# Summing, rounding and subtracting one weight block by halves at the 24 places where two seven-product units meet

## The chip, the cores and the metric

One NeuronCore of a Trainium2 chip runs the whole program. The metric is the device time of one execution in microseconds, and the figure before is the median of three runs. The engines are called by the names of the profile: PE is TensorE (matmuls; PEld are its weight loads), DVE is VectorE, ACT is ScalarE, POOL is GpSimd, and SP only issues transfers.

## What is computed

A decoder trunk of four layers on 256 tokens of width 1024, all in float32. Each layer is a half-weighted SwiGLU, a mixer (attention, SSD, short convolution, attention), and another half-weighted SwiGLU:

```python
def swiglu(x, w_gu, w_down):
    gate, up = jnp.split(x @ w_gu, 2, axis=-1)
    return (jax.nn.silu(gate) * up) @ w_down
...
x = x + 0.5 * swiglu(rmsnorm(x, ffn1_norm[i]), ffn1_w_gu[i], ffn1_w_down[i])
x = x + mixer_i(rmsnorm(x, mix_norm[i]))
x = x + 0.5 * swiglu(rmsnorm(x, ffn2_norm[i]), ffn2_w_gu[i], ffn2_w_down[i])
```

Here w_gu is 1024 x 5632 and w_down is 2816 x 1024. The change touches only the SwiGLU phases, of which there are eight.

## The kernel before, in words

**Split numbers.** Every weight block of 128 x 2048 numbers comes from HBM into one of six slots (three called stage, three in the arena). ACT copies it with rounding into `w_hi` (the line of `split`, L751), DVE subtracts that from the block and writes the rest into `w_lo` (L1134), and PE multiplies in three passes: w_hi by the activations' high part, w_lo by the high part, w_hi by the low part. There are three pairs of w_hi and w_lo, used in turn, so ACT may round block n only when PE has finished block n - 3 (`block_used`). Counting semaphores tie them: `hi_done` and `lo_done` count rounded and subtracted blocks.

**Seven products.** The 2816 hidden columns of a SwiGLU phase are worked in six units, `UNITS = "PSSSSH"`. The four units S compute gate and up of 512 columns as a 2 x 2 block product with seven multiplications instead of eight. The blocks of weights are B11, B12, B21, B22, and four of the seven products use sums of them: A1 = B12 + B11 (written over B11), A3, A2 and A4. The sums A1 and A4 are made on DVE (`weight_sum`, L1274) and counted by `w_summed`; A3 and A2 are made by accumulating transfers that POOL issues (`weight_sums`, L689 and L692), the first after A1's sum, the second after A1's low part. Each product is 12 matmuls of 512 columns (`product`, L1771); each block of the down projection (D0, D1, `down`, L1630) is 24.

**Order.** `ffn_order` writes the blocks of a phase out in one list, and PE, ACT and DVE each walk it. Two adjacent units S meet three times in a phase, 24 times in the program. There the list reads: ... A2, A4 of the unit before; B11 of the next; a down block D1; A1; the transposes of the hidden values; B22; D0; A3; B21; ... So A1 comes after a product and a down block.

**DVE around a meeting.** DVE's loop over i handles what block i - 1 has released, then makes the low part of block i + 2, then a weight sum if one is due. Where units meet it runs: the low part of D1; the whole sum A1 (2048 columns); `second_gate` (a partial sum of 512 columns on the arena, L1247); the partial sum and the first gated product that A4's end releases (L1247, L1243); the low part of A1; the second gated product (L1243); the low part of B22. ACT beside it: a silu (L836), the rounding of A1, a silu (L836), a copy of a product out of its bank (`part`, L840), the rounding of B22 and of D0. After A1 ends on PE, ACT copies that bank out, and B22, which accumulates into it, waits for this copy (`part_copied`).

## Time and profile before

| | us |
|---|---|
| runs of the kernel before | 2014.39, 2014.6, 2016.54 (median 2014.6) |
| profiled execution, its own time | 2014.43 |
| its span in the trace | 2012.7 |
| PE, PEld busy | 1987.9, 1686.0 |
| DVE, ACT, POOL busy | 1681.1, 1243.4, 186.5 |

The span is the trace from the first to the last instruction. A matmul of 512 columns is shown as 0.39 us long, but the next one starts about 0.227 us later; the time of a block on PE is read from the starts. In the same way DVE and ACT rows are shown longer than the distance from one start to the next.

### The profile page before, as it was taken

The numbers are of one execution on the slowest core, as the hardware profiler recorded it, in microseconds if no ns is written. First come the engines' busy times: TensorE is split into PE (matmuls) and PEld (weight loads), VectorE is DVE, ScalarE is ACT, GpSimd is POOL, SyncE is SP. The second block draws the span as 40 slices with busy tenths as digits, with TensorE's granted clock in tenths as the row PEclk, the third lists the DMA queues.
The fourth block names the chain that finished last, engine by engine and source line by source line (L and its number), as shares of the span: only waits on it lengthen the run. The fifth ranks groups of instructions, "written<-read, shape, count | busy, mean of one in ns | idle before, by whom it ended". The sixth has DMA issues, their size and how long they took to land.

```text
span 2012.7 us, 25302 instructions
## 1 busy us (share of the span) xinstructions
PE 1987.9 (99%) x10204; PEld 1686.0 (84%) x10204; DVE 1681.1 (84%) x1570; ACT 1243.4 (62%) x1318; POOL 186.5 (9%) x180
## 2 busy tenths in 40 slices
PE   8999999999999999999999999999999999999998
PEld 6888998888888899988888888988888878998887
DVE  7997568997999689969987997779988997568996
ACT  6665576565666566646666665446665665576664
POOL 1001001010000014411001010001001000001010
PEclk9999999999999999999999999999999999999999
DMA  9896535896797484368986895758986896535992
GB/s 294 273 269 212 168 105 149 273 266 216 230 270 227 156 265 127 127 230 228 279 266 167 272 260 185 213 186 230 284 259 176 267 267 216 174 105 143 276 262 104
DMA packets 250632, 436.65 MB, mean 217 GB/s; under 512 B 10924, under 2 KB 93188, under 8 KB 250004
## 3 DMA queue, kind: packets, MB, share of 16 engines
q1 hardware_dynamic: 215876, 363.39, 53.1%
q0 software_dynamic: 34496, 71.39, 19.7%
q8 instruction: 81, 1.33, 0.3%
q14 instruction: 35, 0.29, 0.0%
q10 hardware_dynamic: 144, 0.26, 0.0%
HBM read 433.92 MB, written 1.08 MB: 216 GB/s over the span
## 4 chain that ended last, share of the span: by engine, by line
PE 74%; DVE 12%; ACT 7%; issue 4%; DMA 2%; SPq 0%; DVEq 0%; POOLq 0%; POOL 0%; ACTq 0%
PE bank L1630 38%; PE bank L1771 23%; PE bank L1636 8%; DVE w_lo L1134 6%; ACT w_hi L751 6%; PE bank L1805 2%; DVE stage L1274 2%; DVE arena L1497 2%; DVE arena L1274 1%; DMA stage<-in_ffn_w_gu 1%; PE bank L1663 1%; DMA arena<-in_ffn_w_gu 1%; PE bank L1976 1%; PE bank L1948 1%; PE bank L1958 0%
## 5 line engine op out<-in xcount | busy, mean ns | idle before, releaser
L1134 DVE TENSOR_TENSOR w_lo<-stage,w_hi 128x2048 fp32r<-128x2048 f32 (+1 forms) x245 | 562.3, 2299 | 89.3 <-ACT w_hi L751 86.9
L751 ACT ACTIVATE w_hi<-stage 128x2048 fp32r<-128x2048 f32 (+1 forms) x245 | 462.9, 1893 | 222.1 <-PE bank L1630 106.3
L1134 DVE TENSOR_TENSOR w_lo<-arena,w_hi 128x2048 fp32r<-128x2048 f32 (+1 forms) x199 | 450.5, 2268 | 80.2 <-ACT w_hi L751 78.5
L751 ACT ACTIVATE w_hi<-arena 128x2048 fp32r<-128x2048 f32 (+1 forms) x199 | 376.7, 1897 | 184.9 <-PE bank L1630 87.3
L1630 PE MATMUL bank<-w_hi,mt_hi 128*128 128x512 f32 x928 | 366.8, 395 | 0.4 <-DVE mt_lo L1383 0.4
L1630 PE MATMUL bank<-w_lo,mt_hi 128*128 128x512 f32 x928 | 361.7, 390 | 0.0
L1630 PE MATMUL bank<-w_hi,mt_lo 128*128 128x512 f32 x928 | 361.0, 390 | 0.0
L1771 PE MATMUL bank<-w_hi,mt_hi 128*128 128x512 f32 x512 | 205.3, 401 | 8.0 <-DVE w_lo L1134 7.9
L1636 PE MATMUL bank<-xt_hi,w_hi 128*128 128x256 f32 x704 | 204.1, 291 | 1.2 <-DVE arena L1497 0.7
L1630 PEld LDWEIGHTS bank<-w_hi,mt_lo 128*128 128x128 f32 x928 | 174.3, 188 | 36.7
L1630 PEld LDWEIGHTS bank<-w_hi,mt_hi 128*128 128x128 f32 x928 | 174.5, 188 | 35.2 <-DVE mt_lo L1383 0.8
L1630 PEld LDWEIGHTS bank<-w_lo,mt_hi 128*128 128x128 f32 x928 | 174.6, 188 | 34.4
L1771 PE MATMUL bank<-w_lo,mt_hi 128*128 128x512 f32 x512 | 200.0, 391 | 0.0
L1771 PE MATMUL bank<-w_hi,mt_lo 128*128 128x512 f32 x512 | 200.0, 391 | 0.0
L1636 PE MATMUL bank<-xt_hi,w_lo 128*128 128x256 f32 x704 | 198.3, 283 | 0.0
L1636 PE MATMUL bank<-xt_lo,w_hi 128*128 128x256 f32 x704 | 195.6, 283 | 0.0
L1630 PE MATMUL bank<-w_hi,xt_hi 128*128 128x512 f32 x448 | 178.9, 401 | 3.6 <-ACT xt_hi L777 1.6
L1630 PE MATMUL bank<-w_lo,xt_hi 128*128 128x512 f32 x448 | 175.3, 393 | 0.0
L1630 PE MATMUL bank<-w_hi,xt_lo 128*128 128x512 f32 x448 | 152.1, 390 | 0.0
L1771 PE MATMUL bank<-w_hi,xt_hi 128*128 128x512 f32 x384 | 151.1, 393 | 0.1
L1771 PE MATMUL bank<-w_hi,xt_lo 128*128 128x512 f32 x384 | 149.8, 390 | 0.0
L1771 PE MATMUL bank<-w_lo,xt_hi 128*128 128x512 f32 x384 | 149.6, 390 | 0.0
(222 smaller groups left out, 2956.3 us busy)
## 6 DMA issues: line engine op xcount, KB each, us to landing
arena<-in_ffn_w_gu SPq DMA_DIRECT2D x82, 1024.0 KB, 5.7
stage<-in_ffn_w_gu SPq DMA_DIRECT2D x78, 1024.0 KB, 5.3
stage<-in_ffn_w_down SPq DMA_DIRECT2D x100, 512.0 KB, 5.2
arena<-in_ffn_w_down SPq DMA_DIRECT2D x76, 512.0 KB, 5.0
arena<-in_ffn_w_gu POOLq DMA_DIRECT2D x35, 1024.0 KB, 9.0
stage<-in_ffn_w_gu POOLq DMA_DIRECT2D x29, 1024.0 KB, 10.1
arena<-in_ffn_w_gu SPq DMA_DIRECT2D x20, 512.0 KB, 6.7
arena<-in_sb_w_qkv SPq DMA_DIRECT2D x16, 512.0 KB, 4.6
```

Of the source, the lines that this page charges most:

```text
L751: act.activation(w_hi[q][:, 0:c], stage[s][:, 0:c], ACT.Copy).then_inc(hi_done, 1)
L1134: dve.tensor_tensor(w_lo[q][:, 0:c], stage[s][:, 0:c], w_hi[q][:, 0:c].bitcast(F32), ALU.subtract).then_inc(lo_done, 1)
L1274: dve.tensor_tensor(to, a, b, ALU.add).then_inc(w_summed, 1)
L1497: dve.scalar_tensor_tensor(chan[:, c, i:SEQ], bank[c][:, 0:SEQ - i], par[:, t:t + 1], chan[:, c, i:SEQ], ALU.mult, ALU.add).then_inc(tap_d ...
L1630: mm = pe.matmul(out_, x_[a], w[b], start=start and (a, b) == (0, 0), stop=stop and (a, b) == (1, 0))
L1636: mm = pe.matmul(out_, w[b], x_[a], start=start and (a, b) == (0, 0), stop=stop and (a, b) == (1, 0), skip_group_check=True)
L1663: mm = pe.transpose(tb[i % 2][:, k * P:(k + 1) * P], xk, ident[:, :])
L1771: mm = pe.matmul(out_[:, :], x[a], w[b], start=start and k == 0 and (a, b) == (0, 0), stop=stop and k == 3 and (a, b) == (1, 0), skip_grou ...
L1805: mm = pe.transpose(tb[b][:, c * SEQ + h * P:c * SEQ + (h + 1) * P], hid[:, h, col:col + P], ident[:, :])
L1948: pe.matmul(z[:, 0:SEQ], kk[:, 0:P], qq, start=False, stop=True, skip_group_check=True)
L1976: pe.matmul(o[:, 0:SEQ], v(0), w[:, 0:SEQ], start=h % 2 == 0, stop=True, skip_group_check=True)
```

## The change

At each of the 24 meetings A1 is made in two halves of 1024 columns. DVE sums the first half and then the second; ACT rounds each half when it is summed; DVE makes the low part of each half when it is rounded; PE starts A1's first two matmul groups (k = 0, 1) when the first half of the low part is there, and waits for the whole block at k = 2. On DVE the partial sum of `second_gate` stands between the half sums and the half low parts, and the low parts now stand ahead of the work that A4's end releases. The first unit S of a phase, which follows unit P, keeps its whole sum. The diff:

```diff
--- before.py
+++ after.py
@@ -98,6 +98,12 @@
     return order + waiting + [(u, f"D{j}") for j in range(down_parts(u))], turned
 
 
+def junctions_to(f, u):
+
+    return f * sum(adjacent(v) for v in range(len(UNITS))) + sum(adjacent(v) for v in range(u + 1))
+
+
+HALF = (slice(0, 1024), slice(1024, 2048))
 FFN_ORDER, TURNED_AFTER = ffn_order()
 N_UNITS, N_SUMS = len(UNITS), UNITS.count("S")
 HOME = {"A1": "B11", "A2": "B11", "A3": "B12", "A4": "B21"}
@@ -429,6 +435,7 @@
         row_done = sem("row_done")
         xn_done, xn_act, xn_gained = sem("xn_done"), sem("xn_act"), sem("xn_gained")
         first_hi, first_lo, last_step = sem("first_hi"), sem("first_lo"), sem("last_step")
+        sum_half, hi_half, lo_half = sem("sum_half"), sem("hi_half"), sem("lo_half")
         xt_ps = sem("xt_ps")
         xg_done = sem("xg_done")
         xt_hi_done = sem("xt_hi_done")
@@ -738,6 +745,13 @@
                 p = max(r for r in range(n_phases) if base[r] <= n)
                 u, name = FFN_ORDER[n - base[p]] if PHASES[p][0] == "ffn" else (0, None)
                 sums = sums_before(nth("ffn", p), u)
+                if name == "A1" and adjacent(u):
+                    act.wait_ge(block_used, n - SPLIT_SLOTS + 1)
+                    act.wait_ge(sum_half, junctions_to(nth("ffn", p), u))
+                    act.activation(w_hi[q][:, HALF[0]], stage[s][:, HALF[0]], ACT.Copy).then_inc(hi_half, 1)
+                    act.wait_ge(w_summed, len(SUM_STEP) * sums + SUM_STEP[name])
+                    act.activation(w_hi[q][:, HALF[1]], stage[s][:, HALF[1]], ACT.Copy).then_inc(hi_done, 1)
+                    return
                 if name in SUM_STEP:
                     act.wait_ge(w_summed, len(SUM_STEP) * sums + SUM_STEP[name])
                 elif name == "A2":
@@ -1273,6 +1287,26 @@
                         to, a, b = w("B21"), w("B21"), w("B11")
                     dve.tensor_tensor(to, a, b, ALU.add).then_inc(w_summed, 1)
 
+                def weight_sum_by_halves(u):
+
+                    w = lambda b: stage[home[p, u, b][0]]
+                    dve.wait_ge(lo_done, b0 + FFN_ORDER.index((u, "B11")) + 1)
+                    dve.wait_ge(stage_in[home[p, u, "B12"][0]], home[p, u, "B12"][1])
+                    dve.tensor_tensor(w("B11")[:, HALF[0]], w("B12")[:, HALF[0]], w("B11")[:, HALF[0]],
+                                      ALU.add).then_inc(sum_half, 1)
+                    dve.tensor_tensor(w("B11")[:, HALF[1]], w("B12")[:, HALF[1]], w("B11")[:, HALF[1]],
+                                      ALU.add).then_inc(w_summed, 1)
+
+                def split_by_halves(u, n):
+
+                    s, q = slot_of[n], n % SPLIT_SLOTS
+                    dve.wait_ge(hi_half, junctions_to(f, u))
+                    dve.tensor_tensor(w_lo[q][:, HALF[0]], stage[s][:, HALF[0]], w_hi[q][:, HALF[0]].bitcast(F32),
+                                      ALU.subtract).then_inc(lo_half, 1)
+                    dve.wait_ge(hi_done, n + 1)
+                    dve.tensor_tensor(w_lo[q][:, HALF[1]], stage[s][:, HALF[1]], w_hi[q][:, HALF[1]].bitcast(F32),
+                                      ALU.subtract).then_inc(lo_done, 1)
+
                 def x_sums():
                     for i, (a, b, op) in enumerate(((xg[:, 1, :], xg[:, 3, :], ALU.subtract),
                                                     (x_sum[:, 0, :], xg[:, 0, :], ALU.subtract),
@@ -1329,13 +1363,16 @@
                         released(*FFN_ORDER[i - 1], i - 1)
                     if i == 1 and N_SUMS:
                         x_sums()
-                    if i + 2 <= len(FFN_ORDER) and (i == 0 or FFN_ORDER[i - 1] != (N_UNITS - 1, "A2")):
+                    if i + 2 < len(FFN_ORDER) and FFN_ORDER[i + 2][1] == "A1" and adjacent(FFN_ORDER[i + 2][0]):
+                        pass
+                    elif i + 2 <= len(FFN_ORDER) and (i == 0 or FFN_ORDER[i - 1] != (N_UNITS - 1, "A2")):
                         split(b0 + i + 2)
                     if i + 1 < len(FFN_ORDER):
                         u, name = FFN_ORDER[i + 1]
                         if name == "B11" and adjacent(u):
-                            weight_sum(u, "A1")
+                            weight_sum_by_halves(u)
                             second_gate(u - 1)
+                            split_by_halves(u, b0 + i + 3)
                         elif i >= 1 and FFN_ORDER[i - 1][1] == "A4" and adjacent(FFN_ORDER[i - 1][0] + 1):
                             hidden_summed(FFN_ORDER[i - 1][0], 1)
                     if i + 2 < len(FFN_ORDER):
@@ -1763,9 +1800,11 @@
                                               start=kh == 0 and k == 0, stop=kh == 1 and k == 3)
                     mm.then_inc(block_used, 1)
 
-                def product(n, out_, x_, start, stop):
+                def product(n, out_, x_, start, stop, whole_from=None):
 
                     for k in range(4):
+                        if k == whole_from:
+                            block_in(n)
                         x, w = x_(k), w_pair(n, 512 * k, 512)
                         for a, b in PASSES:
                             mm = pe.matmul(out_[:, :], x[a], w[b], start=start and k == 0 and (a, b) == (0, 0),
@@ -1808,7 +1847,9 @@
 
                 for i, (u, name) in enumerate(FFN_ORDER):
                     n = b0 + i
-                    if n > 0:
+                    if name == "A1" and adjacent(u):
+                        pe.wait_ge(lo_half, junctions_to(f, u))
+                    elif n > 0:
                         block_in(n)
                     if n == 0:
                         opening_block()
@@ -1830,7 +1871,7 @@
                         product(n, bank[4], x_part(0, 0), True, True)
                     elif name == "A1":
                         pe.wait_ge(xs_lo_done, 4 * (f + 1))
-                        product(n, bank[5], x_sum_part(0), True, True)
+                        product(n, bank[5], x_sum_part(0), True, True, 2 if adjacent(u) else None)
                     elif name == "B22":
                         pe.wait_ge(part_copied, 3 * sums_before(f, u) + 2)
                         product(n, bank[5], x_sum_part(3), False, True)
```

DVE, around the first meeting, the kernel before: the low part of D1, the sum of A1, `second_gate`, the partial sum and gated product that A4 releases, A1's low part, the second gated product, and the low parts of B22 and D0:

```order
L1134 TENSOR_TENSOR w_lo<-stage,w_hi 128x2048 [waits hi_done]
L1274 TENSOR_TENSOR arena<-stage,arena 128x2048 [waits stage_in0]
L1247 TENSOR_TENSOR arena<-arena 128x512 [waits part_copied,part_summed]
L1247 TENSOR_TENSOR arena<-bank,arena 128x512 [waits part_copied,block_used]
L1243 TENSOR_TENSOR arena<-arena 128x512 [waits part_summed,silu_done]
L1134 TENSOR_TENSOR w_lo<-arena,w_hi 128x2048 [waits hi_done]
L1243 TENSOR_TENSOR arena<-arena 128x512 [waits part_summed,silu_done]
L1134 TENSOR_TENSOR w_lo<-arena,w_hi 128x2048 [waits hi_done] x2
```

and changed:

```order
L1148 TENSOR_TENSOR w_lo<-stage,w_hi 128x2048 [waits hi_done]
L1295 TENSOR_TENSOR arena<-stage,arena 128x1024 [waits stage_in0,lo_done]
L1297 TENSOR_TENSOR arena<-stage,arena 128x1024
L1261 TENSOR_TENSOR arena<-arena 128x512 [waits part_copied,part_summed]
L1304 TENSOR_TENSOR w_lo<-arena,w_hi 128x1024 [waits hi_half]
L1307 TENSOR_TENSOR w_lo<-arena,w_hi 128x1024 [waits hi_done]
L1261 TENSOR_TENSOR arena<-bank,arena 128x512 [waits part_copied,block_used]
L1257 TENSOR_TENSOR arena<-arena 128x512 [waits part_summed,silu_done] x2
L1148 TENSOR_TENSOR w_lo<-arena,w_hi 128x2048 [waits hi_done] x2
```

The whole sum became two, A1's low part became two and moved ahead of the partial sum that waits for `block_used`, and the two gated products now stand together.

ACT at the same place, from the first silu to the rounding of D0, before:

```order
L836 ACTIVATE arena<-arena,rstd 128x512 [waits part_summed]
L751 ACTIVATE w_hi<-arena 128x2048 [waits block_used,w_summed]
L836 ACTIVATE arena<-arena,rstd 128x512 [waits part_summed]
L840 ACTIVATE arena<-bank 128x512 [waits block_used]
L751 ACTIVATE w_hi<-arena 128x2048 [waits block_used,stage_in5]
L751 ACTIVATE w_hi<-arena 128x2048 [waits block_used,stage_in4]
```

and changed:

```order
L850 ACTIVATE arena<-arena,rstd 128x512 [waits part_summed]
L751 ACTIVATE w_hi<-arena 128x1024 [waits sum_half,block_used]
L753 ACTIVATE w_hi<-arena 128x1024 [waits w_summed]
L850 ACTIVATE arena<-arena,rstd 128x512 [waits part_summed]
L854 ACTIVATE arena<-bank 128x512 [waits block_used]
L765 ACTIVATE w_hi<-arena 128x2048 [waits block_used,stage_in5]
L765 ACTIVATE w_hi<-arena 128x2048 [waits block_used,stage_in4]
```

The one rounding that waited for the whole sum became two, the first waiting for half the sum.

PE from the last matmul of D1 on, before:

```order
L1630 MATMUL bank<-w_hi,mt_lo 128x512
L1771 MATMUL bank<-w_hi,mt_hi 128x512 [waits xs_lo_done,lo_done]
L1771 MATMUL bank<-w_lo,mt_hi 128x512
L1771 MATMUL bank<-w_hi,mt_lo 128x512
L1771 MATMUL bank<-w_hi,mt_hi 128x512
L1771 MATMUL bank<-w_lo,mt_hi 128x512
L1771 MATMUL bank<-w_hi,mt_lo 128x512
L1771 MATMUL bank<-w_hi,mt_hi 128x512
```

and changed:

```order
L1667 MATMUL bank<-w_hi,mt_lo 128x512
L1810 MATMUL bank<-w_hi,mt_hi 128x512 [waits xs_lo_done,lo_half]
L1810 MATMUL bank<-w_lo,mt_hi 128x512
L1810 MATMUL bank<-w_hi,mt_lo 128x512
L1810 MATMUL bank<-w_hi,mt_hi 128x512
L1810 MATMUL bank<-w_lo,mt_hi 128x512
L1810 MATMUL bank<-w_hi,mt_lo 128x512
L1810 MATMUL bank<-w_hi,mt_hi 128x512 [waits lo_done]
```

No matmul moved; A1's first waits for the first half low part, and its seventh for the whole.

## Rows read from the trace of the kernel before

**Rows 1.** The page's head and part 1: busy us, share of the span, instructions
```profile
span 2012.7 us, 25302 instructions
...
PE 1987.9 (99%) x10204; PEld 1686.0 (84%) x10204; DVE 1681.1 (84%) x1570; ACT 1243.4 (62%) x1318; POOL 186.5 (9%) x180
```

**Rows 2.** Waits of TensorE: us in total, times, longest
```profile
PEld bank L1771 <- DVE w_lo L1134: 19.0, 26, 0.8
...
PE bank L1771 <- DVE w_lo L1134: 7.9, 24, 0.4
```

**Rows 3.** Timeline of PE, 59.4 to 75 us: start, us, then the instruction
```profile
59.45 0.39 PE L1771 MATMUL bank<-w_hi,xt_hi 128*128 128x512 f32 x1
...
62.16 0.45 PE L1771 MATMUL bank<-w_hi,xt_hi 128*128 128x512 f32 x1
...
64.97 0.39 PE L1630 MATMUL bank<-w_hi,mt_hi 128*128 128x512 f32 x1
...
70.19 0.39 PE L1630 MATMUL bank<-w_hi,mt_lo 128*128 128x512 f32 x1
70.91 0.50 PE L1771 MATMUL bank<-w_hi,mt_hi 128*128 128x512 f32 x1 [0.33 <-DVE w_lo L1134]
71.24 0.39 PE L1771 MATMUL bank<-w_lo,mt_hi 128*128 128x512 f32 x1
...
73.54 0.39 PE L1771 MATMUL bank<-w_hi,mt_lo 128*128 128x512 f32 x1
...
74.71 0.47 PE L1771 MATMUL bank<-w_hi,mt_hi 128*128 128x512 f32 x1
```

**Rows 4.** Timeline of PE at the last of the 24 places
```profile
1948.99 0.50 PE L1771 MATMUL bank<-w_hi,mt_hi 128*128 128x512 f32 x1 [0.32 <-DVE w_lo L1134]
```

**Rows 5.** Timeline of DVE, 64 to 77 us
```profile
64.29 2.28 DVE L1274 TENSOR_TENSOR arena<-stage,arena 128x2048 f32<-128x2048 f32 x1
66.49 0.68 DVE L1247 TENSOR_TENSOR arena<-arena 128x512 f32<-128x512 f32 x1
67.10 0.68 DVE L1247 TENSOR_TENSOR arena<-bank,arena 128x512 f32<-128x512 f32 x1
...
68.56 2.29 DVE L1134 TENSOR_TENSOR w_lo<-arena,w_hi 128x2048 fp32r<-128x2048 f32 x1 [0.18 <-ACT w_hi L751]
70.77 0.68 DVE L1243 TENSOR_TENSOR arena<-arena 128x512 f32<-128x512 f32 x1
71.46 4.50 DVE L1134 TENSOR_TENSOR w_lo<-arena,w_hi 128x2048 fp32r<-128x2048 f32 x2
75.87 1.28 DVE L1253 TENSOR_TENSOR mt_lo<-bank,mt_hi 128x512 fp32r<-128x512 f32 x2
```

**Rows 6.** Timeline of ACT, 60 to 75 us
```profile
62.02 0.72 ACT L836 ACTIVATE arena<-arena,rstd 128x512 f32<-128x512 f32 x1
66.61 1.92 ACT L751 ACTIVATE w_hi<-arena 128x2048 fp32r<-128x2048 f32 x1 [3.86 <-DVE arena L1274]
...
69.52 3.71 ACT L751 ACTIVATE w_hi<-arena 128x2048 fp32r<-128x2048 f32 x2
73.97 0.60 ACT L840 ACTIVATE arena<-bank 128x512 f32<-128x512 f32 x1 [0.74 <-PE bank L1771]
```

**Rows 7.** Groups by form, ACT's rounding of 512 columns: busy us, mean ns of one
```profile
L777 ACT ACTIVATE xt_hi<-arena 128x512 fp32r<-128x512 f32 x44 | 27.4, 628 | 44.8 <-DVE arena L1164 44.8
```

**Rows 8.** Two stretches: length, busy time of each engine, clock, DMA share, GB/s
```profile
42.00:62.00 20.00, 20.00 (x93) 16.49 (x91) 19.01 (x13) 13.41 (x10) 0.00 (x0) 1.00 0.99 300
102.61:134.30 31.69, 31.32 (x140) 25.50 (x140) 30.17 (x21) 20.91 (x17) 2.53 (x2) 1.00 0.94 265
```

**Rows 9.** Timeline of POOL, 66 to 73 us: the two accumulating transfers' issues
```profile
66.87 1.27 POOL L689 DMA_DIRECT2D stage<-in_ffn_w_gu  x1 [26.27 <-DVE arena L1274]
71.15 1.26 POOL L692 DMA_DIRECT2D arena<-in_ffn_w_gu  x1 [3.01 <-DVE w_lo L1134]
```

**Rows 10.** Timeline of DVE at 965 us: the longest wait of a weight sum
```profile
965.04 2.29 DVE L1274 TENSOR_TENSOR arena<-arena,stage 128x2048 f32<-128x2048 f32 x1 [1.21 <-DMA stage<-in_ffn_w_gu]
```

## The prediction

> **What bounds the kernel now.** I read the page's head first, then the waits, then the timelines of one meeting, engine by engine. In the head PE is busy for 1987.9 of 2012.7 us [rows 1]: whatever shortens the kernel must take time off PE, and there is little idle time to take. The waits say where a part of it lies: the product line L1771 waited for a low part on DVE 24 times, the number of meetings [rows 2]. The total in that row (7.9 us) is too small, because a matmul is shown longer than the distance to the next. So I take the starts [rows 3]. A product that waits for nothing, A4, runs from 59.45 to 62.16, 2.71 us for twelve matmuls, 0.227 apiece. The last matmul of D1 starts at 70.19 and the first of A1 at 70.91: 0.72 us instead of 0.227, **a hole of 0.49 us**. The next follows after 0.33 us, and from the first of A1 to the twelfth it is 2.63 us where 11 x 0.227 is 2.50: **0.13 us more** is lost in starting again from a standstill. Over the 24 meetings the hole is 0.49 us in the mean (0.32 at one, 0.39 at another, 0.48 to 0.53 at the rest), and the last one has the same form [rows 4].
>
> Why PE waits: the row of DVE [rows 5] has the whole sum from 64.29 to 66.57; ACT starts its rounding at 66.61 and needs 1.92 us [rows 6]; DVE's low part starts at 68.56, having idled 0.18 us for it, and ends at 70.85, just ahead of A1's 70.91. Three whole passes over 2048 columns stand in series, 2.28 + 1.92 + 2.29 us with 0.04 and 0.03 between. Nothing else holds A1: the buffer pair is free once A4 is done (PE is in B11 from 62.16), and D1 has been streaming since.
>
> **The parts of the change, and their costs.**
>
> Prices of the halves. None is in the trace; they lie between the rows of 512 and of 2048 columns. DVE: 0.68 and 2.29 us give 0.68 + 1.61/3 = 1.22 us for 1024; from start to start 0.60 (67.10 less 66.49) and 2.21 (66.49 less 64.29 is 2.20) give 1.14 [rows 5]. ACT: 0.628 us [rows 7] and 1.92 us [rows 6] give 1.06 us; its starts follow 0.11 us sooner than its ends (two roundings in 3.71 us, [rows 6]), so 0.95. Two halves on DVE thus take 2.28 us where a whole takes 2.21: 0.07 more for the sum and 0.07 for the low part, 0.14 us per meeting. On ACT it is about 0.10. The bounds of a half: no less than its share of the whole (1.10, gain nothing), no more than the whole share plus the 0.18 us that DVE idles at a handover, twice per meeting.
>
> The new schedule at the first meeting, from the same anchor (DVE free at 64.29). Half sums 64.29 to 65.51 and 65.43 to 66.65. ACT, idle since its silu at 62.02 + 0.72, rounds half one 65.55 to 66.61 and half two 66.69 to 67.75. DVE's `second_gate` runs 66.57 to 67.25; the low halves 67.17 to 68.39 and 68.31 to 69.53; neither waits, as ACT is ahead. **A1 may start at 68.39; PE comes to it at 70.19 + 0.227 = 70.42.** The second half is there at 69.53, and PE needs it after six matmuls, at 71.78. Both waits of PE are satisfied 2 us early, so the hole goes whole, and so does the standstill.
>
> What moved behind it: the partial sum of A4 and both gated products now start at 69.45, 70.05 and 70.65, the last ending at 71.33. The first two were at 67.10 and 67.70, the last at 70.77 [rows 5]. Who waits for them: the transposes, which PE reaches after A1, at 70.42 + 2.72 = 73.14, so 1.8 us of cover. Then the low part of B22, at 71.25 instead of 71.46, ends at 73.54. ACT: the silu moves from behind the whole rounding to 67.64, the copy behind it, and the roundings of B22 and D0 from 69.52 [rows 6] to about 68.7 for the first; the second waits for D1's end and takes 70.6 to 72.5. A1 ends on PE near 73.3 and ACT is free to copy its bank, which takes 0.60 us [rows 6]. So **the next late thing is B22**: it started 1.17 us after A1's last matmul (73.54 to 74.71, [rows 3]), held by that copy, and now comes at 72.92 + 1.17 = 74.09. Its low part is there 0.55 us before. This is the thinnest cover in the change.
>
> Later in the unit every start hangs on PE's own ends or on the transfers. POOL issues its second accumulating transfer when A1's low part is whole: at 69.5 instead of 70.85, seen at 71.15 [rows 9]; its first, issued at 66.87, moves by 0.08. DVE needs 30.17 of 31.69 us of a unit [rows 8], so 30.3 with the halves, against a new unit of 31.07: it still fits, with 0.8 us. The transfers must go from 265 to 270 GB/s; the stretch before ran at 300 [rows 8]. The granted clock is 1.00, the higher of PE's two levels (2.4 GHz), in both stretches; I count nothing for it.
>
> The rule that speaks against the change: the Trainium skill (Perfetto Trace Analysis, Optimizing Scalar/DVE Operations) gives each operation an overhead of about 60 ns on DVE and 93 ns on ScalarE, and advises larger operations where an engine is saturated, smaller ones where it only causes bubbles on another. The rows agree on the size (0.07 per extra instruction). By its first half, DVE at 95% busy would count as saturated and the sum would be an estimated 24 x 2 x 0.06 = 2.9 us of loss; by its second half a gain.
>
> The sum, per meeting: hole 0.49, standstill 0.13; against it the wait in the middle of A1, which the trace doesn't show. Its bounds are nothing (A4 too begins behind a wait and shows none) and 0.09 (B11 behind its three waits takes 2.81 instead of 2.72 us: 62.16 to the 64.97 at which D1 follows, [rows 3]). I take 0.03, as A1's waits are satisfied long before. 24 x (0.49 + 0.13 - 0.03) = 14.2 us. The profiled execution's own time, 2014.43, becomes 2000.2; the median before, 2014.6, is 0.2 above it, so the forecast is **2000.4 us**. With 0.09 at each start and 0.13 of restart kept it is 24 x 0.40 = 9.6 us, 2004.8; with nothing lost and a few of the odd small holes gone, 15.5, 1999.1.
>
> **The rivals.**
>
> *The stall moves on.* B22's cover of 0.55 us, or the weight sum A4, which waits for POOL's transfer, fails and half of the gain goes back. For it: DVE is busy 95% of the unit, and one such sum waited 1.21 us [rows 10]. Against it: that transfer is issued 1.3 us earlier now, and the unit at 965 us is the exception. Half of 14.2 us gives 2007.5.
>
> *The change doesn't do what it says.* If A1's start were set by something besides the sum, such as D1's banks or the clock, halves would change nothing: 2014.6. For it: the row names only the last releaser. Against it: the low part ends 0.06 us before A1 starts, at every meeting.
>
> *Slower: DVE becomes the bound.* Place: DVE's queue between the sum and B22's low part, where three partial results now stand behind two handovers with ACT. It decides once the four half instructions together cost more than the 1.5 us that DVE idles in a unit [rows 8], 0.38 apiece instead of the 0.035 taken. At 0.5 apiece the unit is 30.17 + 2.0 = 32.17 us, 24 x 0.48 = 11.5 us more: 2026. Against it: the dearest handover here idles 0.18 us. The page's advice for a saturated engine, above, points this way, with its smaller price.
>
> **How the numbers follow.** The forecast's case gets 0.88, the stall that moves on 0.05, no effect 0.04, slower 0.03. The forecast's case by its bounds is 1999.1 to 2004.8; I widen it to 1998.9 and 2005.5, into the second case, so about 0.12 to 0.15 stays outside. About 0.2%, 4 us, is what a measurement of this kernel can tell from no change; a gain of 14.2 or 7.1 us is beyond it. Faster 0.93, within 0.2% 0.04, slower 0.03.
>
> **What the new profile would show.** Right: the wait of L1771's matmuls for DVE's low part gone from the waits; A1's first matmul 0.23 to 0.26 us after D1's last; a product A1 of 2.72 to 2.8 us; half rows of 1.22 us on DVE and 1.06 us on ACT, each low half starting without idle; from one A1 to the next 31.07 us instead of 31.69; POOL's second issue some 3 us after the first instead of 4.3. Wrong: a hole in front of B22 or at k = 2 of A1; idle ahead of the low halves; A4's sum waiting over 1 us for its transfer in most units; or A1 starting as late as before though its low part is early.

## The result, and the profile after

| | us |
|---|---|
| before, six runs | median 2015.07 (2014.39 to 2016.54) |
| changed, six runs | median 2007.14 (2005.56 to 2009.1) |
| ratio | 0.9962, 95% interval 0.9949 to 0.9974 |
| profiled execution changed | 2006.87 (before 2014.43) |

The kernel became faster by 7.7 us by the ratio (5.2 to 10.3 by its interval), about half of the 14.2 forecast, and its runs scatter over 3.5 us where those of before lie within 2.2. The time lies 1.6 us above the range. The head and part 1 of the changed kernel's page:

```profile
span 2005.1 us, 25398 instructions
...
PE 1984.2 (99%) x10204; PEld 1686.6 (84%) x10204; DVE 1677.8 (84%) x1618; ACT 1249.8 (62%) x1342; POOL 186.5 (9%) x180
```

**What the change was to do, it did.** The timeline of PE at the first meeting answers to [rows 3]; the second row is the first matmul of A1:

```profile
70.26 0.39 PE L1667 MATMUL bank<-w_hi,mt_lo 128*128 128x512 f32 x1
70.49 0.39 PE L1810 MATMUL bank<-w_hi,mt_hi 128*128 128x512 f32 x1
...
71.85 0.39 PE L1810 MATMUL bank<-w_hi,mt_hi 128*128 128x512 f32 x1
...
72.98 0.39 PE L1810 MATMUL bank<-w_hi,mt_lo 128*128 128x512 f32 x1
...
74.16 0.47 PE L1810 MATMUL bank<-w_hi,mt_hi 128*128 128x512 f32 x1
```

D1's last matmul and A1's first are 0.23 us apart instead of 0.72, and A1 takes 2.49 us to its twelfth matmul instead of 2.63. The same holds at all 24 meetings: the distance is 0.23 us at each. At k = 2 (71.85) nothing waits. Together that is 0.49 + 0.15 = 0.64 us per meeting, 15.3 us in all from the unrounded starts, slightly more than the 14.2 of the sum. The wait in the middle costs nothing.

The timeline of DVE, up to the unit's A4 sum, answers to [rows 5]:

```profile
64.36 1.22 DVE L1295 TENSOR_TENSOR arena<-stage,arena 128x1024 f32<-128x1024 f32 x1
65.49 1.22 DVE L1297 TENSOR_TENSOR arena<-stage,arena 128x1024 f32<-128x1024 f32 x1
66.63 0.68 DVE L1261 TENSOR_TENSOR arena<-arena 128x512 f32<-128x512 f32 x1
67.23 1.22 DVE L1304 TENSOR_TENSOR w_lo<-arena,w_hi 128x1024 fp32r<-128x1024 f32 x1
68.36 1.22 DVE L1307 TENSOR_TENSOR w_lo<-arena,w_hi 128x1024 fp32r<-128x1024 f32 x1
69.50 0.68 DVE L1261 TENSOR_TENSOR arena<-bank,arena 128x512 f32<-128x512 f32 x1
70.10 1.28 DVE L1257 TENSOR_TENSOR arena<-arena 128x512 f32<-128x512 f32 x2
71.30 4.48 DVE L1148 TENSOR_TENSOR w_lo<-arena,w_hi 128x2048 fp32r<-128x2048 f32 x2
...
82.99 2.29 DVE L1288 TENSOR_TENSOR stage<-stage,arena 128x2048 f32<-128x2048 f32 x1 [0.58 <-DMA arena<-in_ffn_w_gu]
```

Half sums and half low parts of 1.22 us, 1.13 to 1.14 from start to start, no idle ahead of the low halves: the schedule of the prediction to within 0.1 us. The low part of B22 starts at 71.30 (forecast 71.25), and B22 on PE at 74.16 (forecast 74.09), unhindered. The last row is where it went another way: the sum A4 waited 0.58 us for a transfer. ACT, in its timeline ([rows 6]), waited for the same one, 3.30 us:

```profile
65.67 1.06 ACT L751 ACTIVATE w_hi<-arena 128x1024 fp32r<-128x1024 f32 x1 [2.85 <-DVE arena L1295]
66.74 1.06 ACT L753 ACTIVATE w_hi<-arena 128x1024 fp32r<-128x1024 f32 x1
...
75.97 3.72 ACT L765 ACTIVATE w_hi<-stage 128x2048 fp32r<-128x2048 f32 x2 [0.98 <-DMA stage<-in_ffn_w_gu]
82.99 1.92 ACT L765 ACTIVATE w_hi<-arena 128x2048 fp32r<-128x2048 f32 x1 [3.30 <-DMA arena<-in_ffn_w_gu]
```

**Where the other half went.** POOL issued that transfer, the accumulating one for A2, at 69.88 instead of 71.15 [rows 9]:

```profile
67.00 1.27 POOL L696 DMA_DIRECT2D stage<-in_ffn_w_gu  x1 [26.32 <-DVE arena L1297]
69.88 1.26 POOL L699 DMA_DIRECT2D arena<-in_ffn_w_gu  x1 [1.60 <-DVE w_lo L1307]
```

It landed at 82.97 all the same, before at about 82.5, when DVE's A4 sum began, having waited for it there too:

```profile
82.52 2.29 DVE L1274 TENSOR_TENSOR stage<-stage,arena 128x2048 f32<-128x2048 f32 x1 [0.29 <-DMA arena<-in_ffn_w_gu]
```

The time from issue to landing of all 32 such transfers, microseconds minimum, median, maximum, from the view by source line; first the kernel before (L692):

```profile
DMA to landing us min/median/max: 9.9/11.0/12.1
```

and the changed one (L699):

```profile
DMA to landing us min/median/max: 10.0/12.3/14.4
```

The first accumulating transfer, for A3, before (L689):

```profile
DMA to landing us min/median/max: 8.4/8.7/9.3
```

and changed (L696):

```profile
DMA to landing us min/median/max: 8.4/8.7/9.6
```

The second one's median rose by 1.3 us, just as much as it was issued sooner. Counted from the issue of the first, it lands after 4.28 + 11.0 = 15.3 us before and 2.88 + 12.3 = 15.2 us now. PE, though, comes 0.6 us sooner in each unit: at the 24 units behind a meeting the transfer landed 11.4 us (median) after A1's first matmul before, and 12.0 us after it now. The waits of ACT in the changed kernel show that it was late (us in total, times, longest):

```profile
ACT w_hi L765 <- DMA arena<-in_ffn_w_gu: 33.7, 21, 5.0
...
ACT w_hi L765 <- DMA stage<-in_ffn_w_gu: 13.3, 11, 3.6
```

ACT waits for a transfer of w_gu 32 times, 47 us in total; before it was 9 times, 8.7 us. Most of ACT's waits cost nothing (e1_plain below keeps 25 of them); what costs time is DVE's wait, with the A4 sum, for the same transfer. The view of the line of `weight_sum` gives these waits (us, times); the kernel before (L1274):

```profile
  DMA stage<-in_ffn_w_gu: 4.5, 8
  DMA arena<-in_ffn_w_gu: 3.2, 6
```

and the changed one (L1288):

```profile
  DMA arena<-in_ffn_w_gu: 8.5, 8
  DMA stage<-in_ffn_w_gu: 3.7, 9
```

So 14 of the 32 A4 sums already waited for this transfer before, 7.7 us in all, and only one of them longer than 1 us; now 17 wait, 12.2 us in all, three of them longer than 1 us. The chain of what ended last, 80 to 100 us (start, us, what), leads from the transfer to a hole on PE:

```profile
69.88 13.09 DMA arena<-in_ffn_w_gu
...
82.99 1.99 DVE stage L1288
...
85.20 2.17 DVE w_lo L1148
...
93.08 0.61 DVE arena L1261
...
93.83 3.00 PE bank L1810 x12
```

The transfer, A4's sum, A2's low part, then DVE's queue without a gap for 8.5 us, then B11 of the next unit at 93.83, where PE had waited for DVE's partial sum in its bank (`gate_banks_free`): 0.53 us. Over the meetings, the twelve matmuls of A4 and the way to B11 took 2.90 us in the mean where they took 2.73: 4.1 us. Holes ahead of A2, two of them of 1.56 and 0.66 us, add 2.3 us, and the slower matmuls behind them 0.6; before there was none. Small differences, 0.4 in B11 and 0.35 ahead of H0 among them, add 0.7. 15.3 less 4.1, 2.9 and 0.7 is 7.6, and the profiled execution moved by 7.6. A unit without a late transfer takes 31.03 us, where 31.07 was forecast, and the one with it 31.62 (two last rows; length, busy, clock, DMA share, GB/s):

```profile
24.00:30.00 6.00, 5.37 (x26) 4.34 (x25) 5.74 (x6) 5.27 (x8) 0.00 (x0) 1.00 1.04 397
70.00:73.60 3.60, 3.60 (x19) 2.97 (x18) 3.60 (x5) 2.82 (x3) 1.13 (x1) 1.00 1.09 196
70.49:102.11 31.62, 31.25 (x141) 25.55 (x140) 30.11 (x23) 21.31 (x18) 2.70 (x3) 1.00 0.94 267
102.11:133.14 31.03, 31.03 (x142) 25.55 (x140) 29.92 (x23) 21.00 (x18) 2.33 (x3) 1.00 0.95 270
```

The two first rows tell why the transfer is slow. The DMA engines are fully busy in both (share 1.04 and 1.09), but move 397 GB/s with plain loads and 196 GB/s with the two accumulating ones: **here a byte that accumulates costs them twice the time of one that is loaded**. The mean of 265 GB/s against 300 elsewhere, which the prediction took for room, hides that; the shares in the same rows, 0.94 and 0.99 [rows 8], left little.

### The profile page after: what moved, and what is told of

Its sections match the earlier page's. It is cut to its first block, busy times and chain, and to the rows that moved or that the text cites. A ratio compares the mean times of both kernels' runs of the same rounds, so it can differ in the third digit from the quotient of the medians.

```text
span 2005.1 us, 25398 instructions
## 1 busy us (share of the span) xinstructions
PE 1984.2 (99%) x10204; PEld 1686.6 (84%) x10204; DVE 1677.8 (84%) x1618; ACT 1249.8 (62%) x1342; POOL 186.5 (9%) x180
## 4 chain that ended last, share of the span: by engine, by line
PE 79%; DVE 11%; DMA 5%; ACT 3%; issue 2%; SPq 0%; POOLq 0%; POOL 0%; DVEq 0%; ACTq 0%
PE bank L1667 42%; PE bank L1810 24%; PE bank L1673 8%; DVE w_lo L1148 5%; DMA arena<-in_ffn_w_gu 3%; ACT w_hi L765 2%; PE bank L1844 2%; DVE arena L1534 2%; DMA stage<-in_ffn_w_gu 1%; PE bank L1700 1%; DVE arena L1261 1%; DVE stage L1288 1%; PE bank L2017 1%; PE bank L1989 1%; PE bank L1999 0%
## 5 line engine op out<-in xcount | busy, mean ns | idle before, releaser
L1148 DVE TENSOR_TENSOR w_lo<-stage,w_hi 128x2048 fp32r<-128x2048 f32 (+2 forms) x232 | 532.0, 2298 | 83.4 <-ACT w_hi L765 81.1
L765 ACT ACTIVATE w_hi<-stage 128x2048 fp32r<-128x2048 f32 (+2 forms) x232 | 437.7, 1891 | 168.6 <-PE bank L1667 104.8
L1148 DVE TENSOR_TENSOR w_lo<-arena,w_hi 128x2048 fp32r<-128x2048 f32 (+1 forms) x188 | 424.7, 2264 | 77.3 <-ACT w_hi L765 76.6
L765 ACT ACTIVATE w_hi<-arena 128x2048 fp32r<-128x2048 f32 (+1 forms) x188 | 355.6, 1896 | 151.1 <-PE bank L1667 66.7
## 6 DMA issues: line engine op xcount, KB each, us to landing
stage<-in_ffn_w_gu POOLq DMA_DIRECT2D x29, 1024.0 KB, 10.1
```

The lines of the kernel that those rows point to most:

```text
L765: act.activation(w_hi[q][:, 0:c], stage[s][:, 0:c], ACT.Copy).then_inc(hi_done, 1)
L1148: dve.tensor_tensor(w_lo[q][:, 0:c], stage[s][:, 0:c], w_hi[q][:, 0:c].bitcast(F32), ALU.subtract).then_inc(lo_done, 1)
```

## The experiments

Theory 1: the landing of A2's transfer is set by the time of the DMA engines, from the first accumulating transfer on, and no longer keeps up with PE. Theory 2: DVE is the bound with its halves. Theory 3: the sooner issue is itself harmful. All twelve were timed in five rounds; the ratio is to the kernel before, beside which each ran. That kernel's median was 2015.0 to 2016.0 us from one group of runs to the next, so runs of different groups are compared by their ratios.

| kernel | median us | ratio (95%) | A2 transfer, median to landing, us |
|---|---|---|---|
| before | 2015.07 | 1 | 11.0 |
| changed | 2007.14 | 0.9962 (0.9949 to 0.9974) | 12.3 |
| e1_plain | 2001.02 | 0.9931 (0.9919 to 0.9944) | 9.0 |
| e2_plain_before | 2014.86 | 0.9998 (0.9989 to 1.0007) | 8.3 |
| e3_late | 2181.63 | 1.0818 (1.0802 to 1.0834) | 14.5 |
| e4_a3_halves | 2003.32 | 0.9938 (0.9926 to 0.9951) | 11.6 |
| e5_sum_whole | 2013.72 | 0.9990 (0.9981 to 0.9999) | 12.0 |
| e6_order_only | 2024.40 | 1.0041 (1.0029 to 1.0054) | 10.4 |
| e7_a2_first | 2003.18 | 0.9935 (0.9923 to 0.9948) | 10.9 |
| e8_both | 1999.89 | 0.9924 (0.9912 to 0.9937) | 10.5 |
| e9_pe_whole | 2007.47 | 0.9958 (0.9945 to 0.9970) | 12.6 |
| e10_late_held | 2068.76 | 1.0267 (1.0253 to 1.0281) | 9.2 |
| e11_before_held | 2014.72 | 0.9997 (0.9989 to 1.0006) | 9.6 |
| e12_all_held | 2000.94 | 0.9930 (0.9916 to 0.9943) | 10.5 |

**e1_plain and e2_plain_before: the transfer without its accumulation.** In the changed kernel and in the one before:

```diff
-                    pool.dma_start(stage[to][:, :].rearrange("p (k c) -> p k c", k=4), b22,
-                                   accum_op=ALU.add).then_inc(a2_in, 16)
+                    pool.dma_start(stage[to][:, :].rearrange("p (k c) -> p k c", k=4), b22).then_inc(a2_in, 16)
```

> The changed kernel, with POOL's second transfer of each unit (the one for A2) made plain instead of accumulating: it leaves out the addition of B12 + B11 to A2's and A4's weights, all waits stay. Theory 1 (that transfer lands too late because the transfers as a whole are limited from the first accumulating one on, and an accumulating one keeps the engines longer than a plain one): it lands 2 to 3 us sooner, median under 10.5 us from issue instead of 12.3, the waits of ACT and DVE for it go, A4 takes 2.72 us at all 24 meetings, and the time is 1999 to 2001 us. Theory 2 (DVE is the bound with its halves; the transfer's wait is a symptom): the holes ahead of B11 stay and the time is 2005 to 2008.

> The kernel before, with the same transfer made plain (the same addition left out). Both theories: the hole of 0.49 us ahead of A1 hangs on DVE and ACT alone and stays at all 24 meetings; the time moves by no more than the 0.3 us of other holes, 2013 to 2015.5. If it falls by over 4 us, the transfer bound the kernel before as well and theory 1's account of the change is wrong.

Landing, e1_plain, L699:

```profile
DMA to landing us min/median/max: 6.8/9.0/9.9
```

Of the 3.3 us less, 0.5 are POOL's issue, which takes 0.77 us for a plain transfer and 1.27 for an accumulating one. The rows of the DMA queues (packets, MB, share of 16 engines) bear out the double price over the whole program; the changed kernel, POOL's queue and then SP's:

```profile
q0 software_dynamic: 34496, 71.39, 19.7%
q1 hardware_dynamic: 215876, 363.39, 53.4%
```

and e1_plain, POOL's queue:

```profile
q0 software_dynamic: 26304, 71.39, 14.9%
```

The same bytes take (0.197 x 2005.1 - 0.149 x 2001.6) x 16 = 1549 us of one engine less. For the 33.6 MB that no longer accumulate that is 46 us per MB, and SP's plain loads take 47 per MB in all: accumulating costs as much again as loading.

e1_plain came to 2001.02, 6 us below the changed kernel; none of its A4 sums waits for a transfer. A4 and the way to B11 took 2.72 us at 20 of the 24 meetings, where all 24 were expected, and 2.95 to 3.16 at the rest; three of these four end with DVE's partial sum, and why it was late there is open. ACT still waits 25 times for loads, 25 us in all, and the time is the forecast's all the same. In the kernel before, the same edit changed nothing, and the hole ahead of A1 stayed. So the change gave what the sum said as soon as the transfer was in time, and it was the change that made the transfer count. Theory 2 falls as the main cause: DVE's work is the same in e1_plain.

**e3_late: the transfer issued later still.**

```diff
-                    pool.wait_ge(lo_done, base[p] + FFN_ORDER.index((u, "A1")) + 1)
+                    pool.wait_ge(lo_done, base[p] + FFN_ORDER.index((u, "B22" if adjacent(u) else "A1")) + 1)
```

> The changed kernel, but where units meet POOL issues the transfer for A2 only after the low part of B22, near 73.6 us at the first meeting instead of 69.9. Theory 1: the first accumulating transfer and this one share a limit, so the landing hardly moves (82.5 to 84 us at the first meeting) though the issue is 3.7 us later; time from issue to landing falls from 12.3 to 8.6 to 10 us, the kernel's time is 2006 to 2012. Theory 3 (issuing it 1.3 us sooner than before is itself the harm, as it gets into the way of the others): later is better, 2000 to 2004 us. If landing followed the issue by a fixed time, it would come 3.7 us later and the time would rise by some 24 x 3 = 70 us.

All three failed: the time rose by 175 us. Theory 3 is gone. Theory 1 had let the two accumulating transfers share a limit of their own, and that was wrong: issued at 74.1, the transfer took 14.5 us, more than before, not less:

```profile
DMA to landing us min/median/max: 9.9/14.5/15.7
```

It now stood beside and behind B12, D1 and B22, which SP issues at 73.8, 76.0 and 80.3. A2's low part held PE for 5.4 us at the first meeting (4.1 to 6.6 at the 24, 132 us in all), and that stall cost more than itself, 51 us over the 24 A2 blocks behind them: PE's timeline from A2's first matmul shows 0.43 us from start to start,

```profile
93.48 0.79 PE L1810 MATMUL bank<-w_hi,mt_hi 128*128 128x512 f32 x1 [5.28 <-DVE w_lo L1148]
94.08 0.63 PE L1810 MATMUL bank<-w_lo,mt_hi 128*128 128x512 f32 x1
94.50 0.63 PE L1810 MATMUL bank<-w_hi,mt_lo 128*128 128x512 f32 x1
```

and the windows show the granted clock at the lower of its two levels behind it, and back at the upper one after 99 us:

```profile
94.00:99.00 5.00, 5.00 (x13) 3.86 (x12) 5.00 (x4) 0.97 (x1) 0.00 (x0) 0.50 0.84 272
99.00:105.00 6.00, 6.00 (x28) 4.95 (x27) 4.28 (x5) 3.05 (x4) 0.00 (x0) 1.00 0.35 126
```

**e4_a3_halves: the first transfer begins with half a sum.**

```diff
-                    pool.wait_ge(w_summed, 2 * sums_before(nth("ffn", p), u) + SUM_STEP["A1"])
-                    pool.dma_start(stage[other][:, :].rearrange("p (k c) -> p k c", k=4), b22,
-                                   accum_op=ALU.add).then_inc(a3_in, 16)
+                    for half in range(2):
+                        if half == 0 and adjacent(u):
+                            pool.wait_ge(sum_half, junctions_to(nth("ffn", p), u))
+                        else:
+                            pool.wait_ge(w_summed, 2 * sums_before(nth("ffn", p), u) + SUM_STEP["A1"])
+                        pool.dma_start(stage[other][:, HALF[half]].rearrange("p (k c) -> p k c", k=2),
+                                       b22[:, 2 * half:2 * half + 2, :], accum_op=ALU.add).then_inc(a3_in, 16)
```

(ACT waits for 32 per unit.)

> The changed kernel, with the first accumulating transfer (for A3) issued in two halves, the first when half of A1's sum is there (65.6 us at the first meeting), the second after the whole (67.0). Theory 1: the transfers stood idle until 67 us, so work starts 1.1 to 1.4 us sooner, the transfer for A2 lands about 1 us sooner, the holes ahead of B11 and A2 go and the time is 1999.5 to 2003. Theory 2: no change, 2005 to 2008. Against theory 1 it could be that POOL pays 1.27 us for each of the two issues and so gives the lead back: then 2005 to 2008 with A2's issue at about 70.5.

2003.32, just over the range of theory 1 and clearly not the rival's. The first half was issued 1.1 us sooner relative to A1, the second transfer at the same place, and it landed 0.7 us sooner, 11.6 us after its issue in the median.

**e5_sum_whole: which of the three halvings counts.** DVE sums whole; ACT waits for `w_summed` ahead of both halves.

```diff
-                    dve.tensor_tensor(w("B11")[:, HALF[0]], w("B12")[:, HALF[0]], w("B11")[:, HALF[0]],
-                                      ALU.add).then_inc(sum_half, 1)
-                    dve.tensor_tensor(w("B11")[:, HALF[1]], w("B12")[:, HALF[1]], w("B11")[:, HALF[1]],
-                                      ALU.add).then_inc(w_summed, 1)
+                    dve.tensor_tensor(w("B11")[:, :], w("B12")[:, :], w("B11")[:, :], ALU.add).then_inc(w_summed, 1)
```

> The changed kernel with the sum of A1 whole again (one instruction, 2.29 us), rounding, low part and PE's start still by halves. The chain of A1 is then 2.29 + 1.06 + 1.22 us and the first half low part is out near 69.1 us, ahead of PE at 70.42: the hole ahead of A1 stays away at all 24 meetings. Theory 1 (the first accumulating transfer starts at the end of the whole sum and the landing of the second one counts): the whole sum ends 0.07 us sooner, so the landing stays or gains a trace, the holes ahead of B11 and A2 stay, 2005 to 2008 us. If the halves of the sum itself were needed, the hole ahead of A1 comes back in part and the time is over 2009.

The hole stayed away as expected, at all 24 meetings, but the time was 2013.7, by its ratio 2 us below the kernel before: the gain was all but gone, which neither theory had said. DVE's timeline of e5_sum_whole:

```profile
67.88 1.23 DVE L1301 TENSOR_TENSOR w_lo<-arena,w_hi 128x1024 fp32r<-128x1024 f32 x1 [0.59 <-ACT w_hi L751]
...
71.96 4.48 DVE L1148 TENSOR_TENSOR w_lo<-arena,w_hi 128x2048 fp32r<-128x2048 f32 x2
```

Now DVE idles 0.59 us for ACT ahead of the first low half, and everything behind it is 0.7 us later. B22's low part ends at 74.24, past the 74.1 at which PE comes: the cover of 0.55 us that the prediction called the thinnest is used up (B22 started 1.25 to 1.31 us after A1 at 12 meetings, otherwise 1.17). And A4 with its way to B11 took 3.02 us in the mean, 0.11 more than in the changed kernel. DVE loses 0.6 us per unit where it has 0.8 to spare, so a late transfer finds little slack. Block by block the profiled execution (2013.72 against 2006.87) lost 2.1 us at B22 and 2.2 in D0, each with its wait and the slower first matmuls behind it, and 2.7 on the way from A4 to B11. So over half of the loss lies at the two blocks whose low parts now come late out of DVE's queue (the row at 71.96), not at the transfer.

**e6_order_only: the order without the halves,** in the kernel before: `split` of A1 moved as a whole right behind `second_gate`.

> The kernel before with only the order of the change: whole sum, whole rounding, whole low part, but A1's low part ahead of A4's partial sum and the gated products on DVE. A1's chain is as before (2.28 + 1.92 + 2.29 us), so the hole of 0.49 us stays, and the work moved behind it comes 1.2 to 1.8 us later, so that B22's low part ends near 75.3 us where PE comes at 74.7: a second hole of 0.4 to 0.7 us ahead of B22 at each meeting, 2022 to 2034 us. If the order alone gave the gain, the hole ahead of A1 would go and the time would be 2000 to 2008.

2024.4, in the range. The hole ahead of A1 is there in full in PE's timeline,

```profile
72.53 0.50 PE L1774 MATMUL bank<-w_hi,mt_hi 128*128 128x512 f32 x1 [0.33 <-DVE w_lo L1134]
```

and B22 starts 1.36 us after A1's last matmul instead of 1.17, with a restart of 0.06. The second hole is 0.2 us, smaller than expected. Block by block the profiled execution lost 5.9 us at B22 and 2.6 in D0 against the kernel before. The order alone costs 8 us by its ratio. In the changed kernel the halves bring A1's low part forward by more than the order pushes the rest back. What the halves would give in the old order, no run shows.

**e9_pe_whole: PE waits for the whole low part.**

> The changed kernel, except that PE waits for A1's whole low part before its first matmul, as before. By the changed kernel's trace the whole is out at 69.6 us and PE comes at 70.5: nothing waits, so the hole stays away and the time is the changed kernel's, 2005 to 2009 us. If PE's start by halves carried part of the gain, a hole ahead of A1 comes back and the time rises by 2 us or more over the changed kernel's.

2007.47 against 2007.14: PE's own start by halves, with the wait at k = 2, gives nothing.

**e7_a2_first: loads that nobody wants yet are held back.** The next unit's B12 is loaded at 73.6 us and wanted at 95.8. D1 and B22, queued behind it on SP, are held back too: they are issued at 81.72 and 83.74 instead of 75.81 and 80.24.

```diff
+                if name == "B12" and adjacent(FFN_ORDER[i][0]):
+                    sp.wait_ge(a2_in, 16 * sums_before(nth("ffn", p), FFN_ORDER[i][0]))
```

> The changed kernel; SP issues the next unit's B12 (at 73.6 us, wanted at 95.8) and what is queued behind it only after the transfer for A2 has landed. Theory 1, in the form the late issue left it (the second accumulating transfer loses the engines' time to loads that SP issues while it runs and that nobody wants yet): it lands in under 10.5 us in the median instead of 12.3, the waits for it and the holes ahead of B11 and A2 go, 1999 to 2002.5 us. Rival (the accumulating transfers are slow by themselves, whatever runs beside them): landing stays over 11.5 us, time as the changed kernel's or, with B12 and D1 late, 2007 to 2030.

SP's timeline has the next B12 at 81.31, when the transfer for A2 has landed,

```profile
81.31 0.37 SPq L598 DMA_DIRECT2D arena<-in_ffn_w_gu  x1
```

the landing fell to 10.9 us in the median, not quite under the 10.5 expected, and the time to 2003.18, 4 us below the changed kernel (5 by the ratios) and 0.7 over the range:

```profile
DMA to landing us min/median/max: 9.2/10.9/13.1
```

What is left sits mostly in the last unit S of a phase, where nothing is held: there the transfer still took 12.4 us (median) and the way from A4 to H0 1.7 us more than before, over the eight phases together; the way from A4 to B11 kept 0.9.

**e10_late_held: the late issue again, with those loads held back.** Both edits.

> The kernel with the late issue (A2's transfer only after B22's low part, which cost 175 us), now with SP holding back the next B12 and what is queued behind it until A2's transfer has landed. Theory 1 (what made the late transfer land 6 us later was the loads that SP had put in ahead of it and beside it): from issue to landing 14.5 us falls to 7 to 9.5 us, it lands near 82 to 83.5 us, and the time is 2000 to 2015. If the late issue itself was the harm (POOL's own work, or the transfer being slow), landing stays over 11 us after the issue and the time over 2080.

The landing fell from 14.5 to 9.2 us after the issue:

```profile
DMA to landing us min/median/max: 8.4/9.2/15.7
```

The time, 2068.8, missed the expected 2015, because holding back B12 covers only 24 of the 32 units: in each of the eight phases the last unit S, which no S follows, kept the bare late issue, and there a hole of 5.2 to 6.6 us ahead of A2 remains, 47 us in all. With 18 us in the slower matmuls behind them, these more than make up the 54 us by which the time lies over 2015. In the same trace, the 16 late transfers with the loads held back took 8.4 to 10.1 us to land and left three holes ahead of A2, of 0.65 us at most; the eight late ones without took 14.8 to 15.7. So what delayed the transfer in e3_late was the loads beside it. The Trainium skill (DMA: Bandwidth & Descriptors, Queues, rings and completion order) has each DMA engine go round the queues for which it has work, a packet from one after the other. These landings agree with it: loads on SP's queue slow a transfer on POOL's, those issued after it too.

**e11_before_held: the control.**

> The kernel before with the same loads held back: control. The hole ahead of A1 hangs on DVE and ACT, and A2's transfer was hardly waited for, so 2013 to 2016 us, no change, although the landing falls from 11.0 to under 10 us. A gain of over 4 us would mean that the transfers bound the kernel before, too.

The landing fell to 9.6 us, the time stayed (2014.72), the hole ahead of A1 stayed.

**e8_both and e12_all_held: the two remedies together.** e8_both is e4_a3_halves with the lines of e7_a2_first; e12_all_held also holds back H1, the load that stands in that place in a phase's last unit S.

> The held-back loads together with the first accumulating transfer by halves. Theory 1: no hole at any meeting, 1999 to 2001.5 us, less scatter from run to run than the changed kernel's 2005.6 to 2009.1; what the two give apart does not add up, as either alone removes most of the waits. Rival: as the better of the two alone, 2003, or worse.

> The version with both remedies (first transfer by halves, loads held back until A2's transfer has landed), which held nothing back in the last seven-product unit of a phase, now with H1's load held there as well. Theory 1: the few holes left ahead of H0 go (about 1 us over the eight phases), 1999 to 2000.5 us; no time if the few were chance. If H1 then comes late, 2001 to 2006.

e8_both came to 1999.89, its runs within 1999.6 to 2002.2; ACT waits for transfers of w_gu 14 times, 17 us in all, and two A4 sums wait. A4 took 2.72 us at 23 of the 24 meetings. e12_all_held (2000.94; 1999.8 to 2002.0) lies just over the 2000.5 expected and is not distinguishable from e8_both: the eight places it covers held a hole of at most 0.7 us here and there. Both beat the change as made by 6 to 8 us and the kernel before by 14 to 15.

## Why the prediction missed

- **The bound and the hole.** Right: a hole of 0.49 us from three whole passes in series, 24 times, as e2_plain_before and e11_before_held confirm from the other side.
- **Prices of the halves and the schedule to B22.** Right: 1.22 and 1.06 us, times within 0.1 us, B22's low part ahead of PE by more than half a microsecond. The cover of 0.55 us was real, as e5_sum_whole showed by using it up.
- **The saving by itself.** Mis-sized a little: 0.64 us per meeting, not 0.59, since the wait at k = 2 costs nothing and the restart goes whole.
- **The step that failed** is "Later in the unit every start hangs on PE's own ends or on the transfers", with a gain of the transfers read out of a sooner issue: "that transfer is issued 1.3 us earlier now" stood as the argument against the rival. The issue did not set the landing. The landing stays 15.2 us behind the first accumulating transfer's issue, which moved by 0.1 us, while PE came 0.6 us sooner. The wait of 1.21 us for this transfer [rows 10] was only the longest: "the unit at 965 us is the exception" was a misreading, as 14 of the 32 A4 sums waited for it in the kernel before, and a transfer that is already waited for has no slack left. The step "from 265 to 270 GB/s; the stretch before ran at 300" compared bytes where the engines' time counts.
- **The rival that came true** is the first, in its second form ("the weight sum A4, which waits for POOL's transfer, fails and half of the gain goes back"), priced at 2007.5 and given 0.05. It deserved far more, and the range should have reached it. That the price fits to 0.4 us is luck: half was a round share, worked out from nothing. The prediction's sign for this case, "A4's sum waiting over 1 us for its transfer in most units", did not come either (3 of 32): shorter waits, through DVE's queue, were enough.
- **DVE as the bound** did not come; with the sum whole again (e5_sum_whole) its queue costs some 4 us.
- **A small reading.** Two roundings of 1.92 us in 3.71 overlap by 0.13 us, not 0.11; the sum doesn't use it.

## What to carry to other kernels

When a stall is removed from the busiest engine, everything it waits for later in the period must come sooner too, and a transfer comes sooner only if its data does: take its landing from the trace, and count back from there, not from its issue. Where DMA engines are full, look at the share of their time rather than at GB/s, count accumulating bytes by what they cost (here double), and see which loads run beside the urgent one though nobody wants them for another twenty microseconds: holding them back (two lines) returned more than half of what was lost. And of several halvings in one chain perhaps only some are needed: here that of the sum counted and that of PE's start did not; the rounding and the low part were not made whole by themselves.

## What the runs showed of the hardware

A stall on PE of some 5 us is followed by a stretch at half the granted clock (e3_late above), so such a stall costs more than its length. And the opening, in which all versions are alike, comes in two forms. In six of the fourteen profiled executions PE's clock was lower in the stretch from 17 to 24 us, as in e8_both (0.76 in the mean):

```profile
17.00:24.00 7.00, 5.03 (x16) 3.90 (x16) 5.11 (x10) 5.67 (x8) 1.35 (x4) 0.76 1.05 387
```

in the other eight it was not, as in e12_all_held:

```profile
17.00:24.00 7.00, 4.72 (x21) 3.95 (x22) 5.11 (x10) 5.50 (x8) 1.34 (x4) 1.00 1.05 388
```

With the lower clock the first meeting's A1 starts at 72.1 to 72.3 us instead of 70.4 to 70.7 in the versions of the changed kernel, and at 72.5 to 72.9 instead of 70.9 to 71.1 in those of the kernel before: 1.4 to 2.0 us, about 0.1%. The timed runs of the kernel before lie in two groups, around 2014.6 and 2016.3 us, which fits such a step, but the form of their opening isn't known. A difference of that size between single executions of two versions says nothing.
